# A mixture-of-experts stage whose expert blocks sum their rows in the output by gather, add and scatter

**Profile.** The page is one execution under the profiler, slowest core; times in us unless marked ns, Lnnn a source line. Parts: engine busy times, 40 slices in busy tenths (PEclk is TensorE's granted clock), DMA queues, the critical chain, the costliest instruction groups (busy, mean ns, idle before and its releaser), DMA issues. The chain is left out here.

```text
span 2374.1 us, 34806 instructions
## 1 busy us (share of the span) xinstructions
PE 2133.9 (90%) x10371; PEld 962.3 (41%) x10372; DVE 1275.3 (54%) x1186; ACT 785.6 (33%) x897; POOL 415.7 (18%) x351
## 2 busy tenths in 40 slices
PE   6599999989978999999999899945999999999992
PEld 3444444444422322232232255523445454444541
DVE  4744444320038878878878743355353644466650
ACT  2432322221123444444444421232141432244430
POOL 3502000000007214304422200011112112111120
PEclk8699999999989989999999999966999999999996
DMA  7213122141152333134132032343555746488755
GB/s 293 90 36 85 53 75 85 48 140 49 53 158 74 89 90 76 50 90 108 45 80 80 19 116 115 129 163 107 159 162 174 247 132 206 134 282 274 232 172 168
DMA packets 133395, 292.92 MB, mean 123 GB/s; under 512 B 10008, under 2 KB 42784, under 8 KB 133088
## 3 DMA queue, kind: packets, MB, share of 16 engines
q1 hardware_dynamic: 114912, 240.48, 30.9%
q0 software_dynamic: 12048, 43.26, 7.9%
q10 hardware_dynamic: 6384, 8.52, 1.0%
HBM read 228.54 MB, written 72.09 MB: 127 GB/s over the span
## 5 line engine op out<-in xcount | busy, mean ns | idle before, releaser
L962 ACT ACTIVATE prob<-sps 128x1024 f32<-128x1024 f32 (+1 forms) x320 | 286.6, 897 | 347.5 <-PE sps L907 335.8
L998 DVE TENSOR_TENSOR den<-den,prob 128x1024 f32<-128x1024 f32 (+3 forms) x288 | 352.9, 1225 | 75.3 <-ACT prob L962 55.4
L919 PE MATMUL ops<-prob,v 128*64 128x512 f32 (+3 forms) x1280 | 307.2, 560 | 6.6 <-ACT prob L962 3.8
L1584 ACT ACTIVATE act_g<-gps 128x512 f32<-128x512 f32 x40 | 23.9, 598 | 422.4 <-PE gps L1533 422.4
L1502 POOL DMA_INDIRECT s_sum<-ys,idx_to x39 | 62.6, 1604 | 534.2 <-DVE ys L1639 236.9
L870 POOL TENSOR_TENSOR ada_sum<-ada_rows,cond 128x512 f32<-128x512 f32 x8 | 9.5, 1187 | 828.0 <-DMA ada_rows<-in_ada_w_dram 480.8
L611 DVE TENSOR_REDUCE hss<-sq 128x8 f32<-128x512 f32 x64 | 43.8, 685 | 169.5 <-ACT sq L475 169.5
L995 DVE COPY den<-prob 128x1024 f32<-128x1024 f32 x32 | 22.1, 691 | 196.0 <-ACT prob L962 196.0
L903 PE MATMUL sps<-t_lo,t_hi 128*128 128x512 f16 (+3 forms) x320 | 116.7, 367 | 10.9 <-PEq L87 10.9
L524 PE MATMUL acc<-w_hi,u_hi 128*128 128x512 f16 x512 | 124.2, 386 | 0.0
L524 PE MATMUL acc<-w_lo,u_hi 128*128 128x512 f16 x512 | 121.2, 379 | 0.0
(11 more groups left out here) (291 smaller groups left out, 3706.7 us busy)
## 6 DMA issues: line engine op xcount, KB each, us to landing
gate_stage<-in_moe_w_gate_dram SPq DMA_DIRECT2D x16, 2048.0 KB, 9.6
up_stage<-in_moe_w_up_dram SPq DMA_DIRECT2D x16, 2048.0 KB, 14.8
down_stage<-in_moe_w_down_dram SPq DMA_DIRECT2D x16, 2048.0 KB, 7.8
xt<-in_x_dram SPq DMA_DIRECT2D x32, 512.0 KB, 4.0
ada_rows<-in_ada_w_dram SPq DMA_DIRECT2D x32, 512.0 KB, 3.8
w_stage<-in_fox_w_in_dram SPq DMA_DIRECT2D x10, 1024.0 KB, 7.4
s_v<-vt ACTq DMA_DIRECT2D x32, 256.0 KB, 2.0
v<-s_v SPq DMA_DIRECT2D x8, 1024.0 KB, 11.0
```

The source lines that it names most:

```text
L919: mm = nc.tensor.matmul(ops[qc % 2][rows, w0:CH], v[sl][:, j, rows], prob[(i + sl * NS) % NPROB][:, a, w0:CH], start=(j == 0), stop=(i == ...
L962: nc.scalar.activation(prob[(i + sl * NS) % NPROB][:, :, w0:CH], sps[i % 2][:, :, w0:CH], ACT.Exp).then_inc(p_ready, 1)
L998: nc.vector.tensor_tensor(d, d, pr, ALU.add).then_inc(den_step, 1)
```

**Old kernel.**

| what | us |
|---|---|
| time, median of 3 runs (lowest, highest) | 2373.42 (2371.9, 2373.92) |
| profiled execution, its span | 2374.1 |
| TensorE busy | 2133.9 (90%) |
| VectorE busy | 1275.3 (54%) |
| ScalarE busy | 785.6 (33%) |
| GpSimd busy | 415.7 (18%) |
| DMA, mean over the span | 123 GB/s |
| two turns of gathered rows in quiet blocks, start | 2021.1, 2038.0 |
| `ys` of the quiet block between them, end | 2017.2 |
| first and last accumulating scatter issued, of 39 | 1680.4, 2335.0 |

**Task.**

```python
def moe_ffn(u, router_w, router_b, w_gate, w_up, w_down):
    ...
    w = w / jnp.sum(w, axis=-1, keepdims=True)
    y = expert_dispatch(xt, eidx, w_gate, w_up, w_down)   # silu(x @ w_gate[e]) * (x @ w_up[e]) @ w_down[e]
    return jnp.einsum('tk,tkd->td', w.astype(u.dtype), y).reshape(B, S, D)
...
        h = h + g2 * moe_ffn(u, router_w, router_b, moe_w_gate[i], moe_w_up[i], moe_w_down[i])
    return h
```

**Modification.**

`merge` writes h straight into the output instead of the scratch sum. Each expert block gathers its rows of the output into `so_far` (rows of padding are out of bounds and are skipped), VectorE adds them to `ys`, and a plain scatter writes them back. GpSimd's order in a block becomes: gather for b+2, scatter of b-1, then, once all scatters so far have landed, the fetch of the output rows of b. The scratch sum, its spare rows and the stage `finish` are gone.

```diff
@@ merge, route
-                        sp.dma_start(dram["sum"][bass.ds(row, P), :], ht[:, p]).then_inc(h_out[p], 16)
+                        sp.dma_start(out[0, bass.ds(row, P), :], ht[:, p]).then_inc(h_out[p], 16)
...
-                sp.dma_start(dram["sum"][S:S + P, :], K["mod2"][:, 0]).then_inc(spare_out, 16)
-                sp.wait_ge(spare_out, FROM + 16)
@@ experts
+        so_far = m.sb("so_far", [P, 2, D])
+        old_in = m.sem("old_in", soft=True)
+        rows = out[0]
...
                 def body(b, p):
                     gather(b + 2, p)
                     if not is_first(b):
-                        nc.gpsimd.tensor_copy(idx_to[:, 1 - p:2 - p], target[:, bass.ds(b - 1, 1)]).then_inc(s["to_ready"], 1)
-                        pool.wait_ge(s["to_ready"], FROM + b)
-                        pool.wait_ge(s["ys_ready"], FROM + b)
-                        if not isinstance(b, int) or b > 1:
-
-                            pool.wait_ge(y_out, b * 16 - 16)
-                        pool.sem_inc(s["idx_seen"], 1)
-                        pool.indirect_dma_start(out=dram["sum"], out_offset=bass.IndirectOffsetOnAxis(ap=idx_to[:, 1 - p:2 - p], axis=0),
-                                                in_=ys[:, 1 - p], in_offset=None, compute_op=ALU.add).then_inc(y_out, 16)
-
+                        write_back(b - 1, 1 - p)
+                    fetch(b, p)
+
+                def fetch(b, p):
+
+                    nc.gpsimd.tensor_copy(idx_to[:, p:p + 1], target[:, bass.ds(b, 1)]).then_inc(s["to_ready"], 1)
+                    pool.wait_ge(s["to_ready"], FROM + b + 1)
+                    if not is_first(b):
+
+                        pool.wait_ge(y_out, b * 16)
+                    pool.sem_inc(s["idx_seen"], 1)
+                    pool.indirect_dma_start(out=so_far[:, p], out_offset=None, in_=rows,
+                                            in_offset=bass.IndirectOffsetOnAxis(ap=idx_to[:, p:p + 1], axis=0),
+                                            bounds_check=S - 1, oob_is_err=False).then_inc(old_in, 16)
+
+                def write_back(b, p):
+                    pool.wait_ge(s["ys_ready"], FROM + b + 1)
+                    pool.sem_inc(s["idx_seen"], 1)
+                    pool.indirect_dma_start(out=rows, out_offset=bass.IndirectOffsetOnAxis(ap=idx_to[:, p:p + 1], axis=0),
+                                            in_=ys[:, p], in_offset=None, bounds_check=S - 1, oob_is_err=False).then_inc(y_out, 16)
...
@@ experts, TensorE
-                        since(pe, s["ys_ready"], b - 1)
+                        since(pe, s["ys_scaled"], b - 1)
@@ experts, VectorE
                         nc.vector.scalar_tensor_tensor(out=ys[:, 1 - p], in0=yps[:, :], scalar=weight[:, bass.ds(b - 1, 1)], in1=mod2[:, 3],
-                                                       op0=ALU.mult, op1=ALU.mult).then_inc(s["ys_ready"], 1)
-
+                                                       op0=ALU.mult, op1=ALU.mult).then_inc(s["ys_scaled"], 1)
+                        dve.wait_ge(s["ys_scaled"], FROM + b)
+                        dve.wait_ge(old_in, b * 16)
+                        nc.vector.tensor_tensor(ys[:, 1 - p], ys[:, 1 - p], so_far[:, 1 - p], ALU.add).then_inc(s["ys_ready"], 1)
+
+                nc.vector.memset(so_far[:, :, :], 0.0).then_inc(s["blank"], 1)
-def finish(nc, dram, out):
...
-                N = 4
-                for i in range(N):
-                    rows = slice(i * S // N, (i + 1) * S // N)
-                    sp.dma_start(out[0, rows, :], dram["sum"][rows, :]).then_inc(out_done, 16)
-                sp.wait_ge(out_done, FROM + 16 * N)
```

More of the change, by code:

```diff
@@ L1007, in _, with merge @@
                 dve.wait_ge(ol_ready, FROM + PAIRS * QC)
-def merge(nc, x, router_w, K, dram):
+def merge(nc, x, router_w, K, dram, out):
     with ExitStack() as ctx:
@@ L1225, in route @@
             m.sem(n) for n in ("rb_in", "scored", "iotas", "chain", "picked", "ranked", "hot", "info_ps"))
-        first_in, first_hi, first_lo, spare_out = (
-            m.sem(n) for n in ("first_in", "first_hi", "first_lo", "spare_out"))
+        first_in, first_hi, first_lo = (m.sem(n) for n in ("first_in", "first_hi", "first_lo"))
         def spread(ap, n):
@@ L1404, in _, with experts @@
                 then(nc.vector.tensor_copy(K["target"][:, :], pad[:, 0]))
-def experts(nc, source, K, dram):
+def experts(nc, source, K, dram, out):
     with ExitStack() as ctx:
@@ L1438, in experts @@
         y_out = m.sem("y_out", soft=True)
-        names = """to_ready all_added idx_ready idx_seen x_turned x_hi_ready x_lo_ready g_ready silu_ready up_ready
-            hid_ready h_turned h_hi_ready h_lo_ready y_ready ys_ready"""
+        old_in = m.sem("old_in", soft=True)
+        rows = out[0]
+        names = """to_ready blank all_written idx_ready idx_seen x_turned x_hi_ready x_lo_ready g_ready silu_ready up_ready
+            hid_ready h_turned h_hi_ready h_lo_ready y_ready ys_scaled ys_ready"""
         s = {n: m.sem(n + "3") for n in names.split()}
@@ L1494, in body @@
                     if not is_first(b):
-                        nc.gpsimd.tensor_copy(idx_to[:, 1 - p:2 - p], target[:, bass.ds(b - 1, 1)]).then_inc(s["to_ready"], 1)
-                        pool.wait_ge(s["to_ready"], FROM + b)
-                        pool.wait_ge(s["ys_ready"], FROM + b)
-                        if not isinstance(b, int) or b > 1:
-                            pool.wait_ge(y_out, b * 16 - 16)
-                        pool.sem_inc(s["idx_seen"], 1)
-                        pool.indirect_dma_start(out=dram["sum"], out_offset=bass.IndirectOffsetOnAxis(ap=idx_to[:, 1 - p:2 - p], axis=0),
-                                                in_=ys[:, 1 - p], in_offset=None, compute_op=ALU.add).then_inc(y_out, 16)
+                        write_back(b - 1, 1 - p)
[14 more added lines that the diff above has]
+                                            in_=ys[:, p], in_offset=None, bounds_check=S - 1, oob_is_err=False).then_inc(y_out, 16)
+                pool.wait_ge(s["blank"], FROM + 1)
                 gather(0, 0)
@@ L1509, in _ @@
                 pool.wait_ge(y_out, count * 16)
-                pool.sem_inc(s["all_added"], 1)
+                pool.sem_inc(s["all_written"], 1)
             @block.tensor
@@ L1671, in decoder_layer @@
     dram |= {n: scratch("s_" + n, (S, D)) for n in ("v", "u2")}
-    dram["sum"] = scratch("s_sum", (S + P, D))
     source = {"gate": moe_w_gate, "up": moe_w_up, "down": moe_w_down}
@@ L1697, in decoder_layer @@
                 attend(nc, norm_gain, ada_w, ada_b, fox_w_out, K, dram)
-                merge(nc, x, router_w, K, dram)
+                merge(nc, x, router_w, K, dram, out)
         K["token"], K["target"] = m.sb("token", [P, NBT], I32), m.sb("target", [P, NBT], I32)
@@ L1705, in decoder_layer @@
         route(nc, router_b, source, K, dram)
-        experts(nc, source, K, dram)
-        finish(nc, dram, out)
+        experts(nc, source, K, dram, out)
 _INS = ['x', 'c', 'fox_w_in', 'fox_b_f', 'fox_q_gain', 'fox_k_gain', 'fox_w_out', 'norm_gain', 'ada_w', 'ada_b',
```

**Outcome.** Run time went up by 1.9%.

The kernel with the change takes 2417.29 us, median of 4 runs (2416.45 to 2422.1), against 2373.67 for the kernel before (2371.9 to 2374.3, 4 runs). The ratio is 1.0192, 95% interval 1.0172 to 1.0213: 44 us slower. The profiled execution took 2416.79 us, its span is 2415.0.

The account below looks back on a forecast made before the run. The prediction took TensorE to bound the expert blocks, a quiet block repeating every 16.85 us. Its terms summed as 2373 - 30 (final copy) + 68 (expert starts) = 2411 us; it predicted 2410, range 2362 to 2455.

Parts of the forecast that it names:

- Without the final copy some 30 us come back: End of the span: the end comes some 9 us behind the last product instead of 41, giving back about 30 us.
- The gathered rows come 4.5 us late at each of 15 expert starts, 68 us in all: Expert starts: a 17.5 us chain from addition to landed gather against 12.9 us available; TensorE loses some 68 us.
- A plain scatter lands sooner than the accumulating one, even beside the weights: Scatter under weight loads: the accumulating one took nearer 9.7 us, a plain one should be shorter; 6.3 us in the chain.
- VectorE's wait for the fetched rows hides in its idle time; its wait for its own scaling has no price: VectorE in quiet blocks: waiting for fetched rows costs nothing; the wait for its own scaling is given no term.
- Quiet blocks lose nothing: Blocks that start no expert: ys ends 20.8 us before TensorE's turn, so the 17.5 us chain costs nothing.
- The way to the other side: Expert starts: requests land in 4.5 us, chain 15 us, loss 2 us or less each, about 2365 us; faster given 0.23.

**Why the prediction was right, and where its terms were off.**

The forecast was 2410 us, slower, in a range of 2362 to 2455; it came to 2417.3. Its main mechanism is the one measured: the main cause of the slowdown is that GpSimd, in program order, gathers the inputs of a later block only after its scatter has landed and the output rows are fetched, so that TensorE waits for them at nearly every start of an expert. With that gather alone moved ahead of the wait, the kernel took 2367.9 us, 49 less, and TensorE's waits for gathered rows in the blocks, 49.5 us, were gone. That the number came so near is in part luck, as its terms show.

Point by point:

- *Without the final copy some 30 us come back.* Right. From the last product to the end it was 41.6 us before and 12.7 after, 28.9 less; the new end had been taken as 9 us. The kernel before with only its copy and spare rows taken away, accumulating into the output, took 2343.6 us, 31 us less than before. The changed kernel lost 74 us against that one.
- *The gathered rows come 4.5 us late at each of 15 expert starts, 68 us in all.* The mechanism is right, the size is right by luck. At the start near 2030 us the chain from the end of the scaling to the landed rows took 18.4 us (forecast 17.5): 2.2 to the issue of the scatter (1.3), 8.9 from there to the fetch (7.3), 2.1 to the gather (3.5) and 5.2 for its landing (5.4). TensorE lost 3.95 us there. Over all, its waits for gathered rows were 49.5 us at 13 turns, not 68. Two of them, 11.0 and 9.6 us, stand where an expert has a single block and GpSimd's index copy took 4.1 us instead of 0.2 beside VectorE's splits; the other eleven average 2.6 us. What made up the sum was not in the forecast: the clock, since seven of these 13 stops of TensorE were followed by products at a lower granted clock (a mean of 0.62 over 4 us behind the stop of 3.95 us), and TensorE's busy time in the stage rose from 690.6 to 703.6 us for the same products; and 6.9 us more of waiting for VectorE's split of the hidden rows. Together these are 69.1 us. With the gather moved the busy time was 693.3 us.
- *A plain scatter lands sooner than the accumulating one, even beside the weights.* Right: about 8 us against 9.7 there, and 3.3 against 6.3 in the median.
- *VectorE's wait for the fetched rows hides in its idle time; its wait for its own scaling has no price.* The first holds for the most part, and leaving out the second is the step that failed. With the gather moved VectorE stood 50.1 us for fetched rows at 16 turns, and little of that reached TensorE. But 24 us of loss remained, and TensorE waited 23.2 us for VectorE's split of the hidden rows, 2.5 before. Still with the gather moved, the kernel took 2344.0 us with VectorE neither waiting nor adding, with an addition but no wait 2341.8, and with the addition behind a wait for VectorE's own scaling 2361.0, with 17.3 us of TensorE's waits for the split. So about 19 us are that one wait, which the prediction didn't name at all: it holds back the register loads of the next block, about 2.3 us, which otherwise run during the weight splits. The wait for the fetched rows accounts for about 6 us of TensorE's waits (23.2 less 17.3). In the changed kernel most of this was hidden, since TensorE was already late: its waits for the split were only 9.4 us.
- *Quiet blocks lose nothing.* Nothing in the traces speaks against it: all 13 waits for gathered rows lie at expert starts or one block behind them.
- *The way to the other side: the requests land in 4.5 us even beside the weight loads, and the time is about 2365.* It didn't come about: the scatters that the gathers stand behind at expert starts took about 8 us. Times near 2365 came only with a change of order or source: 2367.9 us with the gather moved, 2363.3 with a fetch that didn't wait for the scatter.

The traces' difference of 40.9 us adds up: less 28.9 at the end, plus 49.2 of waits for gathered rows, 6.9 for the split, and 13.0 of busy time at the lower clock make 40.2.

On VectorE's wait for its own result the Trainium skill, page "VectorE: DVE Perf Modes", section "The DRAIN you can't avoid", reports chained operations that take the same time with and without a semaphore after each. Between the scaling and the addition the traces agree within 0.1 us: the addition starts 1.2 us behind the scaling without the wait and 1.3 with it. It doesn't carry over to what follows them here, where register loads stand behind the wait: the split of the hidden rows starts 1.4 us later, the runs differ by 19 us, and the measurement decides.

**What to carry to other kernels.**

When a DMA queue's program gains a wait, look at what stands behind it in program order: here an input gather that needed none of it went out some 8 us later, and moving it gave back 49 of 74 us. Before an accumulating transfer is replaced by fetch, add and store, try to aim it at the final place: that alone gave 31 us here, and no kernel that fetches and adds the true sum came within 24 us of it. A wait of an engine for its own last result also held back the register work that the sequencer had behind it, 19 us in this kernel; look at what stands behind such a wait, above all where another engine needs the next result.

**What the runs showed of the hardware.**

- A plain indirect scatter of 128 rows of 4 KB landed in 3.3 us in the changed kernel, the accumulating one in 6.3 to 6.4 (medians); GpSimd's issue took 1.0 us against 1.6. Beside weight loads they took about 8 and 9.7.
- Behind a stop of TensorE of 3.95 us the granted clock had a mean of 0.62 over the next 4 us. Of the 13 stops seven, of 2.3 to 11.0 us, were followed by slower products and six, of 1.4 to 2.8 us, were not; together they cost 13 us of busy time beside their 49 us of waiting.
- A copy of 128 indices on GpSimd took 4.06 us instead of 0.2, and the issue of a gather 4.34 us instead of 0.99, while VectorE ran a 4.4 us operation with two inputs in SBUF. The Trainium skill, page "SBUF — State Buffer", section "SBUF: two separate sides", tells of a port pair shared by VectorE and GpSimd that one of them holds for a whole instruction; these rows agree with it: the copy ended with the first split, and the gather's issue 0.9 us after the second.
- VectorE's sequencer spent about 2.3 us on the three register loads of a block. They cost the engine nothing where they ran during a longer operation, and 1.2 to 1.7 us of idle time where a wait kept them behind the last result.
